# Linear attention with block decay factors multiplied into K and Q level by level, both directions in one set of seven levels

**Profiler page.** How to read it: one execution, slowest core, us unless ns; L and a number is a source line. 1 busy time by engine, 2 the same in 40 slices (tenths; PEclk the granted TensorE clock), 3 DMA queues, 4 the chain that set the end, 5 groups by cost and what they waited for, 6 DMA issues and landing times. The chain is left out here.

```text
span 3951.4 us, 57506 instructions
## 1 busy us (share of the span) xinstructions
PE 3497.5 (89%) x22472; PEld 2971.5 (75%) x22472; DVE 2206.5 (56%) x3197; ACT 1271.7 (32%) x1862; POOL 1137.1 (29%) x556
## 2 busy tenths in 40 slices
PE   6978698999998976989996999799999996978998
PEld 3758687888887766878885888677778875757886
DVE  4658553655656465454454788624676665345334
ACT  4123342221222234432233445423343333223222
POOL 3205001322322230134432333233222221424442
PEclk8976798999999967999997999899999998988998
DMA  4430001323322600123321212122111111212231
GB/s 172 152 107 1 1 28 38 112 86 117 118 96 87 209 30 1 33 87 127 133 85 48 68 64 68 60 80 65 39 44 38 46 37 33 90 49 91 96 96 58
DMA packets 85329, 295.27 MB, mean 75 GB/s; under 512 B 13506, under 2 KB 14082, under 8 KB 84740
## 3 DMA queue, kind: packets, MB, share of 16 engines
q1 hardware_dynamic: 84836, 290.74, 22.1%
q10 hardware_dynamic: 288, 1.60, 0.1%
HBM read 290.21 MB, written 2.10 MB: 74 GB/s over the span
## 5 line engine op out<-in xcount | busy, mean ns | idle before, releaser
L245 POOL TENSOR_TENSOR mlp_slab_lo<-slab,mlp_slab_hi 128x1024 fp32r<-128x1024 f32 x144 | 361.2, 2511 | 484.6 <-ACT mlp_slab_hi L226 484.5
L245 POOL TENSOR_TENSOR slab_kept_lo<-slab,slab_kept_hi 128x1024 fp32r<-128x1024 f32 x99 | 243.8, 2463 | 749.5 <-ACT slab_kept_hi L226 749.5
L1949 DVE TENSOR_TENSOR mlp_hid_lo<-mlp_sq,mlp_hid_hi 128x512 fp32r<-128x512 f32 (+1 forms) x96 | 215.2, 2242 | 120.2 <-ACT mlp_hid_hi L1905 119.8
L119 PE MATMUL banks<-mlp_hid_hi,mlp_slab_hi 128*128 128x512 f32 (+1 forms) x768 | 279.6, 364 | 0.0
L120 PE MATMUL banks<-mlp_hid_lo,mlp_slab_hi 128*128 128x512 f32 (+1 forms) x768 | 278.8, 363 | 0.0
L121 PE MATMUL banks<-mlp_hid_hi,mlp_slab_lo 128*128 128x512 f32 (+1 forms) x768 | 278.6, 363 | 0.0
L226 ACT ACTIVATE mlp_slab_hi<-slab 128x1024 fp32r<-128x1024 f32 x144 | 151.5, 1056 | 376.5 <-PE banks L121 331.2
L120 PE MATMUL banks<-hT_mlp_lo,mlp_slab_hi 128*128 128x512 f32 (+1 forms) x576 | 205.2, 356 | 0.0
L119 PE MATMUL banks<-hT_mlp_hi,mlp_slab_hi 128*128 128x512 f32 (+1 forms) x576 | 205.0, 356 | 0.0
L121 PE MATMUL banks<-hT_mlp_hi,mlp_slab_lo 128*128 128x512 f32 (+1 forms) x576 | 204.7, 355 | 0.0
L1946 DVE TENSOR_TENSOR mlp_sq<-mlp_tmp 128x512 f32<-128x512 f32 (+1 forms) x96 | 99.0, 1031 | 178.8 <-ACT mlp_tmp L1900 178.8
(11 more groups left out here) (595 smaller groups left out, 9723.4 us busy)
## 6 DMA issues: line engine op xcount, KB each, us to landing
slab<-in_s_mlp_dram SPq DMA_DIRECT2D x192, 512.0 KB, 3.7
proj_vec_slab<-in_s_vec_proj_dram SPq DMA_DIRECT2D x64, 512.0 KB, 3.6
mlp_vec_slab<-in_s_vec_mlp_dram SPq DMA_DIRECT2D x64, 512.0 KB, 3.6
slab<-in_s_ssm_dram SPq DMA_DIRECT2D x48, 512.0 KB, 3.5
slab<-in_s_gdn_dram SPq DMA_DIRECT2D x48, 512.0 KB, 3.5
slab<-in_s_in_dram SPq DMA_DIRECT2D x32, 512.0 KB, 4.5
slab<-in_s_out_dram SPq DMA_DIRECT2D x24, 512.0 KB, 4.0
slab<-in_s_merge_ssm_dram SPq DMA_DIRECT2D x24, 512.0 KB, 3.5
```

What stands on the lines that cost most here:

```text
L119: nc.tensor.matmul(out, lhs.hi, rhs.hi, start=start, stop=False)
L245: self.nc.gpsimd.tensor_tensor(pair.lo[:], self.raw[u % slots][:], pair.hi[:].bitcast(F32), ALU.subtract).then_inc(self.split, 1)
L1949: nc.vector.tensor_tensor(hid.lo[:, u, :], sq[:, u % 2, :], hid.hi[:, u, :].bitcast(F32), ALU.subtract).then_inc(hid_ready, 1)
```

**Timings so far.**

| what | value |
|---|---|
| time, median of 3 | 3953.41 us (3952.99 to 3957.62) |
| the profiled execution's span | 3951.4 us |
| TensorE busy (share of the span) | 3497.5 us (89%) |
| VectorE busy | 2206.5 us (56%) |
| ScalarE busy | 1271.7 us (32%) |
| GpSimd busy | 1137.1 us (29%) |
| stage `gla` of the first layer, from its first instruction (259.0) to its last (436.1) | 177 us |
| its 14 rounds, 304 to 387 | 83 us |
| stage `gla` of the second layer, 1395.4 to 1539.3 | 144 us |
| its 14 rounds, 1437 to 1497 | 60 us |

**Computes.**

```python
def gla_chunk_scan(q, k, v, la, s0, strict):
    B, N, H, _ = q.shape
    C = GLA_CHUNK
    nc = N // C
    to_chunks = lambda a: a.reshape(B, nc, C, H, a.shape[-1]).transpose(1, 0, 3, 2, 4)
    mask = np.tril(np.ones((C, C), bool), k=-1 if strict else 0)[:, :, None]

    def step(S, inp):
        qc, kc, vc, lc = inp
        b = jnp.cumsum(lc, axis=2)
        o_inter = jnp.einsum('bhid,bhde->bhie', qc * jnp.exp(b), S)
        diff = b[:, :, :, None, :] - b[:, :, None, :, :]
        decay = jnp.exp(jnp.where(mask, diff, -jnp.inf))
        A = jnp.einsum('bhid,bhjd,bhijd->bhij', qc, kc, decay)
        o = o_inter + jnp.einsum('bhij,bhje->bhie', A, vc)
        bl = b[:, :, -1:, :]
        S_new = jnp.exp(bl[:, :, 0, :, None]) * S + jnp.einsum('bhjd,bhje->bhde', kc * jnp.exp(bl - b), vc)
        return S_new, o

    S, o = lax.scan(step, s0, (to_chunks(q), to_chunks(k), to_chunks(v), to_chunks(la)))
    return o.transpose(1, 0, 3, 2, 4).reshape(B, N, H, -1), S

def gla_bidir(q, k, v, la_f, la_b, s_f, s_b):
    o_f, s_f_new = gla_chunk_scan(q, k, v, la_f, s_f, strict=False)
    rev = lambda a: a[:, ::-1]
    o_b, s_b_new = gla_chunk_scan(rev(q), rev(k), rev(v), rev(la_b), s_b, strict=True)
    return o_f + rev(o_b), s_f_new, s_b_new

def gla_output(o, g, g_gla, out_dtype):
    B, N = o.shape[:2]
    gate = jax.nn.silu(g.astype(jnp.float32)).reshape(B, N, GLA_HEADS, GLA_DV)
    return (rmsnorm(o, g_gla) * gate).reshape(B, N, GLA_WIDTH).astype(out_dtype)
```

**Patch.** The exponentials of the rounds are replaced by one set of factors made once for each layer. TensorE multiplies the log gates of each tile by a constant 0/1 matrix (`spans`) whose 256 columns sum over every aligned block of 1, 2, 4, ..., 128 tokens, and ScalarE takes the exponential of these sums. K and Q are then carried from level to level: in level `m` each quarter of a group of 4`m` tokens either takes a block's factor by a multiplication (K on GpSimd, Q on VectorE) or is copied over (ScalarE). One array holds the left blocks decayed for one direction and the right blocks decayed for the other, so both directions share a round, and there are 7 rounds in place of 14. In a round TensorE multiplies 64 keys by 64 queries, for each half tile and head; a mask takes both sides of the diagonal. The top level multiplies across the two halves, and its results are placed by ScalarE. After it the arrays hold the decays that the states need, so the separate exponentials for these go. The scaling of the log gates by 1/16 moves into the exponential, two of the four rotations of the attention queries and keys move behind the log gates, the gating by `grow` is done ahead of the outputs, and the outputs are normalised pair by pair of tiles straight from PSUM. The constants become smaller, and the later stage `gdn` reads its 64-wide masks from them in place of copying them out.

Added lines, cut to the core; the lines that they replace are in the kernel shown above.

```diff
+def spread(x, dims, at=0):
+    return bass.AP(x.tensor, x.offset + at, [x.ap[0]] + [list(d) for d in dims])
+SPAN_AT = [0, 128, 192, 224, 240, 248, 252, 254]
...
+        def pieces(out, x, t0, lev, which, at, by):
+            m, n = 1 << lev, C - t0
+            at_x, by_x = (0, 3 * m) if which == 0 else (m, m)
+            for pr in (None,) if t0 == 0 else range(2):
+                tiles = 2 * n if pr is None else n
+                start = t0 * P + (pr or 0) * TOK
+                f_start = ((pr or 0) * C + t0) * 512 + 2 * SPAN_AT[lev] + at
+                for sl in range(1 if m in (1, 32) else 2):
+                    if m == 1:
+                        dims, f = [(4, tiles * 32), (by_x, 2)], [(512, tiles), (8, 32), (by, 2)]
+                    elif m == 32:
+                        dims, f = [(P, tiles), (by_x, 2), (1, m)], [(512, tiles), (by, 2), (0, m)]
+                    else:
+                        dims, f = [(4 * m, tiles * (32 // m)), (1, m)], [(512, tiles), (8, 32 // m), (0, m)]
+                    yield (spread(out, dims, start + at_x + sl * by_x), spread(x, dims, start + at_x + sl * by_x),
+                           spread(spans[:], f, f_start + sl * by))
...
+        def both_turned(x, t0, m):
+            return spread(x[:, :, t0 * P:], [(TOK, 2), (4 * m, (C - t0) * 32 // m), (1, 2 * m)], m)
...
+                pe.wait_ge(moved, U + 1)
                 for t in range(C):
                     pe.wait_ge(la_ready, t + 2)
+                    for pr in range(2):
+                        if pr and t >= 2:
+                            pe.wait_ge(t_exp, 2 * (t - 2) + 1 + 2)
+                        for d in range(2):
+                            last = nc.tensor.matmul(c.ps[:, 6 + t % 2 if pr else t, 256 * d:256 * d + 256], la[:, t, (2 * d + pr) * P:(2 * d + pr + 1) * P],
+                                                    c.spans, start=True, stop=True)
+                        last.then_inc(t_full, 1)
+                def sibling_products(K, Q, across, w, done):
+                    for e in range(4):
+                        t, pr = first + 2 * w + e // 2, e % 2
+                        for kb in range(2):
+                            for h in range(2):
+                                r, k0, q0 = slice(64 * h, 64 * h + 64), t * P + 64 * kb, t * P + 64 * (1 - kb if across else kb)
+                                last = nc.tensor.matmul(c.ps[64 * kb:64 * kb + 64, 2 * w + h, 64 * e:64 * e + 64],
+                                                        K[r, pr, k0:k0 + 64], Q[r, pr, q0:q0 + 64], start=True, stop=True)
+                    last.then_inc(done, 1)
+                pe.wait_ge(t_exp, 2 * C + 1)
+                for w in range(W):
+                    sibling_products(c.gqk[:, 2:4, :], c.gqk[:, 0:2, :], False, w, own_full)
+                pool_means(1)
+                for lev in range(LEVELS):
+                    if lev:
+                        pe.wait_ge(q_next, lev + 1)
+                        pe.wait_ge(q_moved, lev + 1)
+                        pe.wait_ge(k_next, lev + 1)
+                        pe.wait_ge(k_moved, lev + 1)
+                    else:
+                        pe.wait_ge(q_begun, 5)
+                    for w in range(W):
+                        pe.wait_ge(a_read, lev * W + w + 2)
+                        sibling_products(k_same[lev % 2], q_same[lev % 2], lev == TOP, w, a_full)
+                    if lev in (1, 3):
+                        pool_mix(lev // 2)
+                pe.wait_ge(top_read, W + 1)
...
...
+                    for pr in range(2):
+                        act.wait_ge(t_full, 2 * t + pr + 2)
+                        nc.scalar.activation(spread(spans[:], [(1, 2), (2, 256)], (pr * C + t) * 512),
+                                             c.ps[:, 6 + t % 2 if pr else t, :].rearrange("p (s n) -> p s n", s=2), ACT.Exp, scale=1.0 / 16).then_inc(t_exp, 1)
+                act.wait_ge(t_exp, 2 * C + 1)
+                nc.scalar.activation(ebl[:], spread(spans[:], [(512, C), (C * 512, 2), (1, 2)], 2 * SPAN_AT[LEVELS]), ACT.Copy).then_inc(ebl_ready, 1)
+                nc.scalar.activation(gg[:, first:], c.tok[:, first:, C_GG:C_GG + 256].rearrange("p t (h e) -> p t h e", h=4), ACT.Silu).then_inc(gates, 1)
+                act.wait_ge(k_copied, 2)
+                for lev in range(TOP):
+                    m = 1 << lev
+                    if lev:
+                        act.wait_ge(a_full, lev * W + 1)
+                        act.wait_ge(k_turned, lev + 1)
+                    nc.scalar.activation(both_turned(k_same[(lev + 1) % 2], 0, m), both_turned(k_ways, 0, m), ACT.Copy).then_inc(k_moved, 1)
+                    if lev:
+                        act.wait_ge(q_turned, lev + 1)
+                    else:
+                        act.wait_ge(own_full, W + 1)
+                        act.wait_ge(q_begun, 5)
+                    nc.scalar.activation(both_turned(q_same[(lev + 1) % 2], first, m), both_turned(q_ways, first, m), ACT.Copy).then_inc(q_moved, 1)
...
+                act.wait_ge(a_full, TOP * W + 1)
+                act.wait_ge(k_turned, TOP + 1)
+                nc.scalar.activation(half(k_same[1], 0, 1), half(k_ways, 0, 1), ACT.Copy).then_inc(k_moved, 1)
+                act.wait_ge(q_turned, TOP + 1)
+                nc.scalar.activation(half(q_same[1], first, 0), half(q_ways, first, 0), ACT.Copy).then_inc(q_moved, 1)
+                for w in range(W):
+                    s = slice(512 * w, 512 * w + 512)
+                    act.wait_ge(a_read, (TOP + 1) * W - W + w + 2)
+                    nc.scalar.activation(O[64:, s], D[64:, s], ACT.Copy).then_inc(top_moved, 1)
+                    act.wait_ge(a_full, TOP * W + w + 2)
+                    nc.scalar.activation(entries(O, w)[0:64], wave(w)[0:64], ACT.Copy)
+                    act.wait_ge(top_moved, w + 2)
+                    nc.scalar.activation(entries(D, w)[64:], wave(w)[64:], ACT.Copy).then_inc(top_read, 1)
...
...
+                pool.wait_ge(t_exp, 2 * C + 1)
+                pool.wait_ge(k_copied, 2)
+                for lev in range(TOP):
+                    m = 1 << lev
+                    same, other_ = k_same[lev % 2], k_same[(lev + 1) % 2]
+                    if lev:
+                        pool.wait_ge(a_full, lev * W + 1)
+                        pool.wait_ge(k_next, lev + 1)
+                        pool.wait_ge(k_turned, lev + 1)
+                        pool.wait_ge(k_moved, lev + 1)
+                    for out, x_, f in pieces(other_, same, 0, lev, 0, 2, 3):
+                        last = nc.gpsimd.tensor_tensor(out, x_, f, ALU.mult)
+                    last.then_inc(k_next, 1)
+                    pool.wait_ge(k_moved, lev + 2)
+                    for out, x_, f in pieces(k_ways, same, 0, lev, 1, 1, 5):
+                        last = nc.gpsimd.tensor_tensor(out, x_, f, ALU.mult)
+                    last.then_inc(k_turned, 1)
...
...
+                    nc.vector.scalar_tensor_tensor(out=la[:, t, :], in0=c.ps[:, t, :], scalar=0.0, in1=t0_[:, t, :],
+                                                   op0=ALU.min, op1=ALU.subtract).then_inc(la_ready, 1)
                 dve.wait_ge(la_ready, C + 1)
...
+                rotate(2)
                 rotate(3)
...
+                dve.wait_ge(t_exp, 2 * C + 1)
+                for pr in range(2):
+                    q = c.gqk[:, pr, s0:].rearrange("p (n s) -> p n s", s=2)
+                    for out, at, by in ((q_same[0], 1, 1), (q_ways, 0, 3)):
+                        f = spread(spans[:], [(512, C - first), (4, 64), (by, 2)], (pr * C + first) * 512 + at)
+                        nc.vector.tensor_tensor(out[:, pr, s0:].rearrange("p (t n s) -> p t n s", t=C - first, s=2),
+                                                q.rearrange("p (t n) s -> p t n s", t=C - first), f, ALU.mult).then_inc(q_begun, 1)
+                for w in range(W):
+                    dve.wait_ge(own_full, w + 2)
+                    nc.vector.tensor_tensor(entries(D, w), wave(w), c.ident_64.unsqueeze(1).unsqueeze(1).to_broadcast([P, 2, 4, 64]), ALU.mult).then_inc(a_read, 1)
+                dve.wait_ge(q_begun, 5)
+                for lev in range(TOP):
+                    m = 1 << lev
+                    same, other_ = q_same[lev % 2], q_same[(lev + 1) % 2]
+                    if lev:
+                        dve.wait_ge(a_full, lev * W + 1)
+                        dve.wait_ge(q_next, lev + 1)
+                        dve.wait_ge(q_turned, lev + 1)
+                        dve.wait_ge(q_moved, lev + 1)
+                    for out, x_, f in pieces(other_, same, first, lev, 0, 3, 1):
+                        last = nc.vector.tensor_tensor(out, x_, f, ALU.mult)
+                    last.then_inc(q_next, 1)
+                    mask = c.sides[:, lev, :].bitcast(U32).unsqueeze(1).unsqueeze(1).to_broadcast([P, 2, 4, 64])
+                    for w in range(W):
+                        dve.wait_ge(a_full, lev * W + w + 2)
```

(87 more changed lines are left out.)

239 lines of the change are left out of this document (84 added, 155 removed).

**Predicted.** The prediction took no single engine as full (TensorE busy 76, VectorE 70 of layer 1's 83 us). Gains of 45 in rounds, 3 per layer ahead and 4 per layer in the tail, about 59, cut to 54, gave 3899 us, range 3870 to 3930.

**After the run.** The edit saved 2.2% of the run time.

The kernel after took 3870.55 us (median of 4, 3862.25 to 3873.02), the kernel before beside it 3953.2 us (median of 4, 3947.81 to 3957.62): a ratio of 0.9784 with a 95% interval of [0.9769, 0.9799], 82.7 us less. The prediction was 3899 us, 54 us less. The profiled execution after took 3862.25 us, the fastest of the four, with a span of 3860.5 us, 90.9 less than before.

What follows compares the result with a forecast made beforehand.

Steps and rivals of the forecast that it cites:

- 45 us from the rounds: Both layers' rounds: seven replace fourteen, 54 us in place of 83 and 44 in place of 60.
- Faster, by fewer rounds with products that keep up: Whole kernel: the predicted outcome, faster at 3899 us, chance 0.92; same had 0.03, slower 0.05.
- 4 us gained in each layer: Tail behind the rounds: loses 5 us of Q and K exponentials, gets 64-row products and a shorter normalising.
- A round of 6.5 us in layer 1 and 5.5 in layer 2: Length of one new round with waits between engines; before, 5.9 and 4.3 us.
- 60 ns a record: TensorE in the rounds, estimated at clock 0.6: 96 records about 6 us in layer 1, 64 about 4 in layer 2.
- 4.5 us in layer 1, with 2 us for Q: VectorE per round: three masked copies at 0.69 to 0.89 us each plus about 2 us of Q multiplications.
- its way to a slower kernel: Rounds: slow GpSimd multiplications and VectorE slowed beside them, a round reaching 15 us, about 3975 us; slower had chance 0.05.
- GpSimd's pieces of 384 elements at three times the 0.91 us of the old row: Rounds, slower case: GpSimd's multiplications with strided and repeated operands cost 11 us a round; the forecast proper had 3.7.
- what goes ahead of the six rounds: Beginning of each layer's rounds: 6 us in the first layer and 4 in the second.
- the top level: Last of the seven rounds, together with six rounds: about 9 us in the first layer and 7 in the second.
- The lead-in, 3 us gained in each layer: Ahead of the rounds: two rotations and the scaling leave the path, 3 us gained in each layer.
- the block sums cost what the cumulated sums did: Lead-in ahead of the rounds: the new block sums were taken to cost about the same as the old cumulated sums.

**Why the kernel is 83 us faster, and why 54 were forecast.**

The forecast added 45 us from the rounds, 6 from the lead-in ahead of them and 8 from the tail behind them, and cut the 59 to 54. Measured were 83, from 3953.2 to 3870.55 us.

The main cause: the two linear-attention stages fell from 321 to 236 us. 53 us of it are the rounds (147 to 94): VectorE goes through 7 rounds in place of 14, and TensorE, which was nearly full before, needs 25 ns a product record in place of 98 (mean granted clock of layer 1's rounds 0.75 and 0.62) and no longer holds them. Another 36 us are the tail (95 to 59), where the decays that the levels have carried along replace exponentials and multiplications made behind the last score, and the normalising is shorter. The lead-in gave 4 us back. (The rounds are counted from the moment when the sums or factors are ready.) The stages were measured in one profiled execution before and one after, whose spans differ by 91 us.

**Faster, by fewer rounds with products that keep up: right.** Neither part does it alone. With the old product of 128 keys put back into the new kernel, the rounds took 113 us, 34 less than before and 19 more than after; where the granted clock was 1.00 throughout (layer 1) the old form cost 6.6 us, where it was 0.66 on average 12.5. With small products alone in the old kernel, its rounds gained only 11 us, and VectorE, busy for 75.7 of 78.7 us in layer 1, took over as the limit. The Trainium skill, "TensorEngine Tiling (Array Packing)", section Key Properties, says that different tiles of the array can load weights and multiply in parallel. The trace agrees: in layer 1 64-key records are 24 to 26 ns apart and as many 128-key records 58 (98 in layer 2, at the lower clock), while one record's mean length in layer 1 is about the same (269 and 273 ns). No run separates the parallel tiles from the halved weights.

**The tail, "4 us gained in each layer": this is the step that failed, in size.** It gained 20.4 and 15.2 us. The forecast counted the removed exponentials of Q and K as 5 us a layer and the shorter normalising as a small gain, and set the new 64-row products of A and V against them. The runs price the parts: with the exponentials and multiplications put back, the tails were 15.8 us longer in all (the whole time says 15, give or take 12); with the old normalising put back, 11.6 us; with the outputs' products held back behind the last state, 4.7 us. The last two were read from the tails of one profiled execution each; the whole time was too uncertain to show them. Together 32.1 of 35.7, if the parts add up, which no run tried; the rest isn't attributed. The products that were counted as a cost became a gain: 96 records of 64 rows take 3.84 us in layer 1, where 48 of 128 rows took 9.5, and they stand ahead of the states (behind them they took 6.03). The old trace had the waits: in layer 1, 6.4 us between the last score and K's turning, 7.5 us in which TensorE waited for VectorE ahead of the outputs, and 12.1 us from the last product to the end. Now they are 0.05, 1.5 and 2.3 (two waits), and 6.3.

**A round of 6.5 us in layer 1 and 5.5 in layer 2: near, by luck, since two errors cancel.** It was 5.5 and 5.4. TensorE was put at 60 ns a record, 6 us a round in layer 1; it needs 25 ns, 2.4 us for 96 records, and is busy for only 26.7 of 49 us there. VectorE was put at 4.5 us in layer 1, with 2 us for Q; it needs 5.5, of which the three masked copies are 2.0 and Q's multiplications nearly all of the rest. What was missing in Q's price comes from GpSimd: with GpSimd's multiplications of K left out of five rounds, VectorE's multiplications of 384 elements, 0.70 to 1.15 us by the group, fell to 0.56 to 0.60, its copies out of PSUM stayed at 0.73, a round of layer 1 took 4.4 us, and the rounds of the two layers lost 6.6 and 10.8 us. The forecast named VectorE slowed beside GpSimd as part of its way to a slower kernel; that was real and costs 17 us of the rounds. The other part, GpSimd's pieces of 384 elements at three times the 0.91 us of the old row, was not: in layer 1 their four groups took 1.1 to 1.5 us on the mean. The Trainium skill, "SBUF — State Buffer", section SBUF: two separate sides, says that VectorE with two SBUF inputs and GpSimd share a port pair that one holds for a whole instruction. The run agrees in which operations suffer: those with two SBUF inputs, and not the copies out of PSUM; the port itself shows in no trace here. The time given for that slower kernel, 3975 us, doesn't follow from its round of 15 us: six rounds at 15 in place of 6.5 and 5.5 are 108 us more than the forecast in the two layers, some 4007 us. The other terms of the rounds were off too, and cancel in part: what goes ahead of the six rounds took 10.3 and 8.5 us where 6 and 4 were put, the top level 6.0 and 4.1 where 9 and 7 were.

**The lead-in, 3 us gained in each layer: half right.** To the moment when the factors are ready it was 0.3 and 3.3 us longer than it had been to the cumulated sums. By the forecast's own cut, where VectorE takes up the first scores (304.06 and 1437.27), it was 4.0 and 0.5 us shorter. That rotations and scaling leave the path was right in layer 1: TensorE's products for the sums begin 3.5 us sooner behind the stage's start (0.9 in layer 2). That the block sums cost what the cumulated sums did was wrong: TensorE needs 12.3 us for them in place of 8.6 in layer 1 and 8.1 in layer 2, and VectorE's and GpSimd's first multiplications wait for them and for the last exponential behind them. This was read from the two traces and not tried by a run.

The measured 3870.55 us lies at the lower end of the range, 3870 us. By the forecast's cut the rounds gained 44.8 us for 45 and the lead-in 4.5 for 6 (by the factors' readiness 52.9 and -3.6), so what moved the time away from 3899 us was the tail.

**What to carry to other kernels.**

When a change makes intermediate results that later work can use, walk the later stretch step by step and price every wait between its last input and its end, as carefully as the loop that the change is about: here the loop was forecast within 2 us with its lead-in, and the tail was off by 28. A loop with two engines near full needs both relieved: each alone gave 34 and 11 us of a possible 53. And price VectorE's operations from rows in which GpSimd works at the same time, if it will.

**What the runs showed of the hardware.**

The granted clock of TensorE doesn't follow its busy share as the records show it. In the rounds of the kernel before, layer 1, by the windows view:

```profile
...
303.50:314.60 11.10, 9.06 (x114) 8.60 (x114) 9.87 (x12) 5.19 (x6) 8.62 (x10) 0.96 0.01 2
314.60:325.80 11.20, 10.73 (x93) 10.00 (x92) 11.20 (x15) 4.39 (x3) 7.58 (x10) 0.50 0.00 1
325.80:336.90 11.10, 9.92 (x124) 8.67 (x124) 10.94 (x16) 4.13 (x4) 9.31 (x11) 0.81 0.01 1
...
348.00:359.00 11.00, 11.00 (x106) 11.00 (x106) 10.08 (x13) 2.48 (x2) 5.65 (x7) 0.50 0.01 1
359.00:370.00 11.00, 11.00 (x107) 11.00 (x107) 10.12 (x15) 3.05 (x3) 8.13 (x10) 0.50 0.01 1
...
```

TensorE is shown busy through the last two, and through all of 336.9 to 381.4, and yet the clock stays at 0.50, the level of 1.2 GHz. With the same product form put back into the new kernel it was granted 1.00, 2.4 GHz, through all of layer 1's rounds (busy 52.1 of 55.8 us) and 0.66 on average in layer 2's (52.9 of 57.6), within one execution, at 58 and 98 ns a record. In layer 2 the clock fell in a stretch in which TensorE was less busy and did not rise again when it was full:

```profile
...
1404.20:1415.00 10.80, 7.67 (x97) 6.80 (x95) 10.23 (x14) 2.80 (x4) 9.44 (x8) 0.83 0.01 2
1415.00:1425.80 10.80, 10.80 (x104) 10.80 (x102) 6.84 (x15) 2.35 (x4) 3.65 (x4) 0.50 0.00 0
...
```

In layer 1 of that execution it stayed at 1.00 through a stretch with 8.52 of 10.8 us busy. Why the two layers differ stays open.

VectorE's multiplications of 384 elements took 0.70 to 1.15 us by the group beside GpSimd's and 0.56 to 0.60 without them, up to twice as long; in the second layer, pieces of 128 elements took 0.34 to 0.91 us by the group and 0.29 without them. The copy out of PSUM under a mask took 0.73 us either way.
